# Four softmax-attention stages of a two-block fp32 transformer forward: the transposes of a step issued ahead of the scores two steps later, and the VectorE order rewritten

## The chip, the cores and the metric

One NeuronCore of one Trainium2 chip. The time is device microseconds of one launch, and the number compared is the median over runs. TensorE is called PE below, VectorE DVE, ScalarE ACT and SyncE SP.

## The reference, cut to what matters

Two small transformers run one after the other on 256 tokens of width 1024. Each has two layers, so there are four attention stages, and after each of them comes a mixture of experts. What the change touches is masked or plain softmax attention:

```
def _masked_softmax(s, mask):
    s = jnp.where(mask, s.astype(jnp.float32), NEG_INF)
    p = jnp.where(mask, jnp.exp(s - jnp.max(s, axis=-1, keepdims=True)), 0.0)
    return p / jnp.maximum(jnp.sum(p, axis=-1, keepdims=True), 1e-30)
...
        s = jnp.einsum('cbhqd,cbhkd->cbhqk', qb, k) * scale      # diff
        p = _masked_softmax(s, mask)
        a = p[0] - lam_full * p[1]
        return jnp.einsum('bhqk,bhkv->bhqv', a.astype(v.dtype), v)
...
        sc = jnp.einsum('bqkgd,bskd->bkgqs', qb, k) * scale       # gqa
        pr = jax.nn.softmax(sc.astype(jnp.float32), axis=-1).astype(v.dtype)
        return jnp.einsum('bkgqs,bskd->bqkgd', pr, v)
```

The other two stages are `nsa` (for each head a selected and a windowed softmax, which with 256 tokens are both causal over all keys, plus a small compressed part) and `mla`.

## The kernel before, in words

Every engine has its program written out by hand, and they meet at semaphores only. The four attention stages share one function per engine, each called `attention(name)`. A stage is a list of steps; a step is two score maps of 256 x 256: 8 steps in `diff`, 16 in `nsa`, 4 in `mla`, 8 in `gqa`. Step n passes through these parts:

- `scores(n)` on PE (lines 962 to 967 for the causal stages, 972 for the others): two PSUM banks, b and b+1, with b alternating by parity of n. It waits for `exp_done` of step n-2, which had the same banks.
- `neg_max(n)` on DVE (L1849 and L1850, or L1852, then L1854): row maxima from PSUM, times -scale. It waits for `scores(n)`.
- `exps(n)` on ACT (L1540): four exponentials into SBUF, with row sums. It waits for `neg_max(n)`.
- `normalise(n)` on DVE (L1859 first, then L1861 to L1866 in `diff`, L1871 and L1876 in the others): it waits for `exps(n)`.
- `transposes(n)` on PE (L832): three, six or eight 128 x 128 blocks. It waits for `normalise(n)`.
- `move(n)` on ACT (L1550 to L1554): the transposed blocks from PSUM to SBUF.
- `values(n)` on PE (L1000 and L1003, and L1011 for the compressed part of `nsa`; L1016 in the others): it waits for `move(n)`, and for its output bank, of which there are two, used in turn (`o_bank`).
- `outputs(n)` on DVE (L1882): the output bank to SBUF, which frees the bank.

Each engine takes its parts in the order in which they are written, and a part that waits holds up all behind it on that engine. PE's order before is S0 S1, then for each i: S(i+2), T(i), V(i-1) (S scores, T transposes, V values). DVE's is M0 M1, then for each i: N(i), M(i+2), O(i-2) (M neg_max, N normalise, O outputs). ACT's is E(i), move(i-1).

In `diff` and `nsa` some steps also carry a piece of another matrix product, `ada_other` (L930, 64 matmuls), right behind `values`: after steps 0 to 5 in `diff`, after steps 1, 5, 9 and 13 in `nsa`. It takes the next output bank in turn, and ACT's `ada_row` (L1465) empties it, queued behind `move`. So `values(1)` of `diff` waits for `outputs(0)`, `values(2)` for `outputs(1)`, and so on.

Weights come in through a ring of 12 slots of 1 MB, loaded by SP in the order of use; a load waits until the slot's last user is done. The mixtures of experts that follow the attention stages live on this stream.

Of the kernel before, what the change touches and what calls it, by code (L numbers as in the profile page):

```python
# [127 lines left out]
def program(nc, A, out):  # L128

    ctx = ExitStack()  # L130
    with ctx:
        sems = {}

        def S(name):
            if name not in sems:
                sems[name] = ctx.enter_context(nc.semaphore(name))
            return sems[name]
# [495 lines left out]
        def p_of(x):  # L633
            return soft[x["kind"]][x["n"] % 2].rearrange("p (u n) -> p u n", u=2)
# [4 lines left out]
        def stat(x, what):  # L639
            a = ("max", "bias", "sum", "coef").index(what)  # L640
            return mx[:, x["n"] % 2, 4 * a:4 * a + 4]
# [183 lines left out]
        def _(pe):  # L825
# [5 lines left out]
            def tr(dst, src, k=P):  # L831
                return nc.tensor.transpose(dst, src, ident[0:k, 0:k])  # L832
# [102 lines left out]
            def o_bank(user):  # L935
                if user >= 2:
                    pe.wait_ge(S(users[user - 2][0]), users[user - 2][1])
                return user % 2

            def ada_other(x):  # L940
                ada_part(ADA_FIRST + x, ps[:, o_bank(o_user["ada", x]), 0:T])
# [9 lines left out]
            def attention(name):  # L951
                xs = st_span[name]
                ada = ADA_STEP.get(name, ())

                def scores(x):

                    n, b = x["n"], 2 + 2 * (x["n"] % 2)
                    if n >= 2:
                        pe.wait_ge(S("exp_done"), n - 1)
                    if x["causal"]:  # L960
                        for u, (q, k, _) in enumerate(x["pairs"]):
                            mmul(ps[:, b + u, 0:P], q[:, 0:P], k[:, 0:P], start=True, stop=False, skip_group_check=True)
                        for u, (q, k, _) in enumerate(x["pairs"]):
                            mmul(ps[:, b + u, P:P + T], q[:, P:T], k, start=False, stop=False, skip_group_check=True)
                        for u in range(2):
                            for o0 in (0, T):
                                last = mmul(ps[:, b + u, o0:o0 + P], identb[:, :], trib[:, :], start=False,
                                            stop=o0 == T, skip_group_check=True)
                    else:
                        for tt in range(TT):  # L970
                            for u, (q, k, _) in enumerate(x["pairs"]):
                                last = mmul(ps[:, b + u, T * tt:T * tt + T], q[:, P * tt:P * tt + P], k,
                                            start=True, stop=True, skip_group_check=True)
                    last.then_inc(S("s_done"), 1)

                def transposes(x):
                    n, p = x["n"], p_of(x)
                    pe.wait_ge(S("p_ready"), n + 1)
                    if x["kind"] == "diff":
                        if n >= 2:  # L980
                            pe.wait_ge(S("pt_ready"), n - 1)
                        for i in range(3):
                            last = tr(ps[:, 6 + n % 2, P * i:P * i + P], p[:, 1, P * i:P * i + P])
                    else:
                        if n >= 1:
                            pe.wait_ge(S("pt_ready"), n)
                        for u in range(2):
                            for i, blk_ in enumerate([0, 1, 2] if x["causal"] else [0, 2, 1, 3]):
                                last = tr(ps[:, 6 + u, P * i:P * i + P], p[:, u, P * blk_:P * blk_ + P])
                    last.then_inc(S("t_done"), 1)  # L990
# [30 lines left out]
                scores(xs[0])  # L1021
                scores(xs[1])
                for i, x in enumerate(xs):
                    if i + 2 < len(xs):
                        scores(xs[i + 2])
                    transposes(x)
                    if name == "nsa" and i == 0:
                        pe.wait_ge(S("pc_ready"), 1)
                        b = o_bank(o_user["pc"])
                        for g in range(2):  # L1030
                            for tt in range(TT):
                                last = tr(ps[:, b, T * g + P * tt:T * g + P * tt + P],
                                          PC[:, tt, 8 * g:8 * g + 8, :].rearrange("p h n -> p (h n)"))
                        last.then_inc(S("pct_mm"), 1)
                    if i >= 1:
                        values(xs[i - 1])
                        if i - 1 in ada:
                            ada_other(ADA_X[name] + ada.index(i - 1))
# [731 lines left out]
        def _(dve):  # L1770
# [3 lines left out]
            def link(ins):  # L1774

                chain[0] += 1
                ins.then_inc(S("dve_chain"), 1)
                dve.wait_ge(S("dve_chain"), chain[0])
# [63 lines left out]
            def attention(name):  # L1842
                xs = st_span[name]

                def neg_max(x):
                    n, b, m = x["n"], 2 + 2 * (x["n"] % 2), stat(x, "max")
                    dve.wait_ge(S("s_done"), n + 1)
                    if x["causal"]:
                        V.tensor_reduce(m[:, 0:2], ps[:, b:b + 2, 0:P], AX, ALU.max)  # L1849
                        link(V.tensor_reduce(m[:, 2:4], ps[:, b:b + 2, P:P + T], AX, ALU.max))  # L1850
                    else:
                        link(V.tensor_reduce(m.rearrange("p (t u) -> p u t", t=TT),  # L1852
                                             ps[:, b:b + 2, :].rearrange("p u (t n) -> p u t n", t=TT), AX, ALU.max))
                    V.tensor_scalar(stat(x, "bias"), m, -x["scale"], None, ALU.mult).then_inc(S("nm_ready"), 1)  # L1854

                def normalise(x):
                    p, r = p_of(x), stat(x, "coef")
                    dve.wait_ge(S("exp_done"), x["n"] + 1)
                    link(V.reciprocal(r, stat(x, "sum")))  # L1859
                    if x["kind"] == "diff":  # L1860
                        link(V.tensor_tensor(r[:, 1:4:2], r[:, 1:4:2], coef[:, 0:2], ALU.mult))  # L1861
                        for tt, cols in enumerate((slice(0, P), slice(P, P + T))):
                            last = V.tensor_scalar(p[:, 0, cols], p[:, 0, cols], r[:, 2 * tt:2 * tt + 1], None, ALU.mult)
                        link(last)
                        for tt, cols in enumerate((slice(0, P), slice(P, P + T))):
                            last = V.scalar_tensor_tensor(p[:, 1, cols], p[:, 1, cols], r[:, 2 * tt + 1:2 * tt + 2],  # L1866
                                                          p[:, 0, cols], ALU.mult, ALU.add)
                    else:
                        if x["coef"] is not None:
                            r3 = r.rearrange("p (t u) -> p t u", t=TT)  # L1870
                            link(V.tensor_tensor(r3, r3, x["coef"], ALU.mult))  # L1871
                        for tt, cols in enumerate((slice(0, P), slice(P, P + T)) if x["causal"] else
                                                  (slice(0, T), slice(T, 2 * T))):
                            w = cols.stop - cols.start
                            rb = r[:, 2 * tt:2 * tt + 2].rearrange("p (u o) -> p u o", o=1).to_broadcast([P, 2, w])
                            last = V.tensor_tensor(p[:, :, cols], p[:, :, cols], rb, ALU.mult)  # L1876
                    last.then_inc(S("p_ready"), 1)

                def outputs(x):
                    if x["last"]:  # L1880
                        dve.wait_ge(S("v_done"), x["n"] + 1)
                        V.tensor_copy(x["out"], ps[:, o_user[x["n"]] % 2, 0:T]).then_inc(S("o_evac"), 1)  # L1882

                neg_max(xs[0])
                neg_max(xs[1])
                for i, x in enumerate(xs):
                    normalise(x)
                    if i + 2 < len(xs):
                        neg_max(xs[i + 2])
                    if i >= 2:  # L1890
                        outputs(xs[i - 2])
                for x in xs[-2:]:
                    outputs(x)
                dve.wait_ge(S("o_evac"), o_after[name])

# [477 lines left out]
```

## Time and profile before

| | us |
|---|---|
| median of 3 runs | 2516.19 |
| lowest, highest | 2514.74, 2520.56 |
| the profiled execution, its time | 2520.56 |
| its span in the trace | 2518.8 |
| its mean granted PE clock | 0.851 of full speed |

| engine | busy us | share of the span | instructions |
|---|---|---|---|
| PE matmul | 1900.0 | 75% | 13131 |
| PE weight load | 1201.3 | 48% | 13131 |
| DVE | 434.9 | 17% | 978 |
| ACT | 398.7 | 16% | 815 |

The shares are averages over stages with different limits. PE's matmul rows have modelled ends and overlap one another, so a distance is best taken from start to start.

### The profile page before, as it was taken

The page shows a single profiled execution, that of the slowest core. Times are in us where ns is not written, and L with a number is a line of the kernel's source. Part 1 is how long each engine was busy: PE and PEld are TensorE (multiplying, and loading weights), DVE is VectorE, ACT ScalarE, POOL GpSimd, SP SyncE. Part 2 cuts the span into 40 slices and gives each one's busy share as a digit, 9 for nine tenths or more (in the row PEclk, how much of TensorE's full clock was granted, in tenths as well). Part 3 has the DMA queues.
Part 4 walks back from the last instruction along what each step waited for, and adds up shares of the span by engine and source line. Part 5 has one row for each costly group of instructions (what it writes and reads, how often), then busy time and mean ns, then how long its engine had stood idle before and what let it go on. Part 6 is the DMA issues. An engine that isn't in the chain of part 4 may idle for free.

```text
span 2518.8 us, 30631 instructions
## 1 busy us (share of the span) xinstructions
PE 1900.0 (75%) x13131; PEld 1201.3 (48%) x13131; DVE 434.9 (17%) x978; ACT 398.7 (16%) x815; POOL 0.6 (0%) x5
## 2 busy tenths in 40 slices
PE   6988888879987788697875767665698757575665
PEld 4857555557575455475761414121386514141222
DVE  2232211112622011104220101000115200000001
ACT  2031211112522011114020101000113301010001
POOL 0000000000000000000000000000000000000000
PEclk8998899988988899897688878787789878787877
DMA  9674799986527999941019999999930299999993
GB/s 356 204 283 169 292 420 420 407 270 233 185 101 285 420 420 420 358 151 50 18 66 398 414 418 414 417 421 422 346 117 34 70 423 410 422 410 422 421 422 135
DMA packets 187061, 759.87 MB, mean 302 GB/s; under 512 B 28045, under 2 KB 95545, under 8 KB 109241
## 3 DMA queue, kind: packets, MB, share of 16 engines
q1 hardware_dynamic: 186220, 756.34, 76.0%
q8 instruction: 98, 1.61, 0.3%
q10 hardware_dynamic: 716, 1.72, 0.2%
q14 instruction: 27, 0.21, 0.0%
HBM read 826.16 MB, written 1.05 MB: 328 GB/s over the span
## 4 chain that ended last, share of the span: by engine, by line
PE 50%; DMA 36%; DVE 7%; ACT 3%; SPq 2%; issue 2%; ACTq 0%; POOLq 0%; DVEq 0%
DMA ring<-in_w 21%; PE ps L849 18%; DMA ring<-in_moe_w_up 14%; PE ps L1224 6%; PE ps L1136 5%; PE ps L1247 3%; PE ps L832 2%; PE ps L920 2%; PE ps L930 2%; PE ps L1107 2%; PE ps L1060 1%; SPq L785 1%; PE ps L1256 1%; PE ps L1122 1%; PE ps L861 1%
## 5 line engine op out<-in xcount | busy, mean ns | idle before, releaser
L1224 PE MATMUL ps<-ring,ptb 128*32 128x512 f32 x2048 | 313.7, 772 | 214.9 <-DMA ring<-in_w 207.3
L1224 PEld LDWEIGHTS ps<-ring,ptb 128*32 128x32 f32 x2048 | 87.6, 136 | 435.5 <-issue 433.2
L1247 PE MATMUL ps<-ring,kT 128*32 128x512 f32 x1024 | 159.1, 783 | 76.5 <-DMA ring<-in_w 76.4
L849 PE MATMUL ps<-xT,ring 128*128 128x256 f32 (+2 forms) x640 | 145.7, 390 | 17.5 <-DVE yT L2098 9.5
L849 PEld LDWEIGHTS ps<-xT,ring 128*128 128x128 f32 (+2 forms) x640 | 120.4, 189 | 42.8 <-DVE yT L2098 11.1
L1136 PE MATMUL ps<-ring,yT 128*32 128x256 f32 x1536 | 98.6, 415 | 48.5 <-DMA ring<-in_moe_w_up 38.6
L1247 PEld LDWEIGHTS ps<-ring,kT 128*32 128x32 f32 x1024 | 41.2, 138 | 186.3 <-issue 185.3
L1136 PE MATMUL ps<-ring,vt 128*32 128x256 f32 x1536 | 99.6, 418 | 35.8 <-DMA ring<-in_moe_w_up 32.9
L849 PE MATMUL ps<-oT,ring 128*128 128x256 f32 x512 | 113.1, 383 | 3.8 <-DVE oT L1830 1.6
L849 PE MATMUL ps<-hT,ring 128*128 128x256 f32 x480 | 109.4, 387 | 5.3 <-ACT hT L1494 5.3
L849 PEld LDWEIGHTS ps<-oT,ring 128*128 128x128 f32 x512 | 98.2, 192 | 18.2 <-DVE oT L1833 1.9
L849 PEld LDWEIGHTS ps<-hT,ring 128*128 128x128 f32 x480 | 92.3, 194 | 24.5 <-issue 11.1
L1136 PEld LDWEIGHTS ps<-ring,yT 128*32 128x32 f32 x1536 | 59.7, 119 | 91.2 <-issue 70.8
L2092 DVE TENSOR_TENSOR kT<-pb,ps 128x1024 f32<-128x1024 f32 x8 | 9.8, 1221 | 518.5 <-ACT pb L1634 518.5
L1136 PEld LDWEIGHTS ps<-ring,vt 128*32 128x32 f32 x1536 | 59.0, 120 | 78.9 <-issue 57.3
L1122 PE MATMUL ps<-Dp,oT 128*128 128x256 f32 x384 | 90.3, 391 | 6.2 <-DVE Dp L2025 6.2
L1146 PE MATMUL ps<-pn,qT 128*128 128x256 f32 x384 | 89.2, 385 | 1.8 <-ACT qT L1621 1.8
L1163 PE MATMUL ps<-ring,kT 128*32 128x512 f32 x768 | 87.4, 595 | 2.1 <-DVE kT L2046 2.1
L1634 ACT ACTIVATE pb<-ps 128x1024 f32<-128x1024 f32 x8 | 8.2, 1023 | 508.9 <-PE ps L1224 508.9
L1122 PEld LDWEIGHTS ps<-Dp,oT 128*128 128x128 f32 x384 | 74.0, 197 | 16.2 <-issue 6.4
L1146 PEld LDWEIGHTS ps<-pn,qT 128*128 128x128 f32 x384 | 71.0, 190 | 21.3 <-issue 12.6
L2044 DVE TENSOR_TENSOR kT<-pb,ps 128x256 f32<-128x256 f32 x24 | 10.1, 422 | 365.6 <-PE ps L1136 365.6
(392 smaller groups left out, 2005.1 us busy)
## 6 DMA issues: line engine op xcount, KB each, us to landing
ring<-in_w SPq DMA_DIRECT2D x384, 1024.0 KB, 20.7
ring<-in_moe_w_gate SPq DMA_DIRECT2D x96, 1024.0 KB, 13.6
ring<-in_moe_w_up SPq DMA_DIRECT2D x96, 1024.0 KB, 13.9
ring<-in_moe_w_down SPq DMA_DIRECT2D x96, 1024.0 KB, 10.5
ring<-in_ada_w SPq DMA_DIRECT2D x48, 1024.0 KB, 7.2
ring<-in_diff_w_in SPq DMA_DIRECT2D x12, 1024.0 KB, 12.1
ring<-in_w_o SPq DMA_DIRECT2D x8, 1024.0 KB, 7.4
ring<-in_ple_gate_w SPq DMA_DIRECT2D x8, 1024.0 KB, 21.2
```

The costliest lines, as they stand in the source:

```text
L785: sp.dma_start(ring[:, (n0 + s) % RING, :], w[l, 4 * i + (4 * groups[0] + j)][:, SLOT * kk:SLOT * kk + SLOT])\
L832: return nc.tensor.transpose(dst, src, ident[0:k, 0:k])
L849: last = mmul(o, l, r, start=start, stop=stop)
L920: last = mmul(ps[:, 2, 0:T], K("ones"), sq[:, T * c:T * c + T], start=(c == 0), stop=(c == C - 1))
L930: last = mmul(dst[32 * j:32 * j + 32, :], cpad[:, k, :], ada_view(n)[:, k % 2, T * j:T * j + T], start=(k == 0), stop=(k == C - 1))
L1107: last = mmul(ps[:, 4 + k // 4, P * (k % 4):P * (k % 4) + P], h_tokk[:, tt, k, :], Dg[:, tt, :], start=(tt == 0), stop=(tt == 1))
L1122: last = mmul(ps[:, bank + k % 4 // 2, T * (k % 2):T * (k % 2) + T], h_tokk[:, tt, k, :], Dp[:, tt, :], start=(tt == 0), stop=(tt == 1))
L1136: last = mmul(ps[32 * j:32 * j + 32, a, 0:ff], xs[:, k, s0 + 32 * j:s0 + 32 * j + 32], w[j][:, ff * k:ff * k + ff], start=(k == 0), stop=( ...
L1146: last = mmul(ps[:, 2 + c // 2, T * (c % 2):T * (c % 2) + T], Yg[:, P * c:P * c + P], Cgb[:, g % 2, :], start=(g == 0 and c % 2 == 0), sto ...
L1163: last = mmul(ps[32 * j:32 * j + 32, 6 + h, :], hidT[:, c, 32 * j:32 * j + 32], w[j][:, D * c + 512 * h:D * c + 512 * h + 512], start=(c = ...
L1224: last = mmul(ps[32 * j:32 * j + 32, 2 * a + h, 0:width], xg[:, k, 32 * j:32 * j + 32], w[j][:, ff * k2 + width * h:ff * k2 + width * h + ...
L1247: last = mmul(ps[32 * j:32 * j + 32, 6 + h, :], hidT[:, c, 32 * j:32 * j + 32], w[j][:, D * c2 + 512 * h:D * c2 + 512 * h + 512], start=(c ...
```

## The change

On PE `transposes(i)` is issued ahead of `scores(i+2)` instead of behind it. On DVE the loop is written anew: it issues `neg_max(i)`, `normalise(i-1)`, `outputs(i-3)`. Written out, DVE's order goes from

M0 M1 | N0 M2 | N1 M3 | N2 M4 O0 | N3 M5 O1 | N4 M6 O2 ...

to

M0 | M1 N0 | M2 N1 | M3 N2 O0 | M4 N3 O1 | M5 N4 O2 ...

The waits of each part, the instructions and their number are the same. ACT's order isn't changed.

```diff
@@ -1021,9 +1021,9 @@
                 scores(xs[0])
                 scores(xs[1])
                 for i, x in enumerate(xs):
+                    transposes(x)
                     if i + 2 < len(xs):
                         scores(xs[i + 2])
-                    transposes(x)
                     if name == "nsa" and i == 0:
                         pe.wait_ge(S("pc_ready"), 1)
                         b = o_bank(o_user["pc"])
@@ -1881,15 +1881,14 @@
-                neg_max(xs[0])
-                neg_max(xs[1])
                 for i, x in enumerate(xs):
-                    normalise(x)
-                    if i + 2 < len(xs):
-                        neg_max(xs[i + 2])
-                    if i >= 2:
-                        outputs(xs[i - 2])
-                for x in xs[-2:]:
+                    neg_max(x)
+                    if i >= 1:
+                        normalise(xs[i - 1])
+                    if i >= 3:
+                        outputs(xs[i - 3])
+                normalise(xs[-1])
+                for x in xs[-3:]:
                     outputs(x)
                 dve.wait_ge(S("o_evac"), o_after[name])
```

## Rows read from the trace of the kernel before

**Rows 1.** The chain that ended last, its shares by engine.
```profile
PE 50%; DMA 36%; DVE 7%; ACT 3%; SPq 2%; issue 2%; ACTq 0%; POOLq 0%; DVEq 0%
```

**Rows 2.** Windows: the four attention stages, then a stretch ahead of an expert stage.
```profile
core 0: us, PE busy (x) PEld busy (x) DVE busy (x) ACT busy (x) POOL busy (x), PEclk, DMA share, GB/s
134.70:186.70 52.00, 43.64 (x536) 27.13 (x536) 24.75 (x81) 20.79 (x81) 0.00 (x0) 0.93 0.83 308
628.90:704.30 75.40, 67.13 (x692) 42.74 (x692) 44.88 (x127) 40.67 (x151) 0.00 (x0) 0.94 0.49 180
1161.50:1182.80 21.30, 17.41 (x96) 12.44 (x96) 12.78 (x24) 11.48 (x36) 0.00 (x0) 0.92 0.10 42
1897.20:1930.20 33.00, 28.54 (x192) 18.38 (x192) 24.91 (x48) 22.86 (x72) 0.00 (x0) 0.89 0.00 1
...
735.00:765.00 30.00, 18.82 (x86) 17.09 (x86) 12.77 (x57) 12.91 (x20) 0.00 (x0) 0.65 0.00 0
```

**Rows 3.** Waits of PE in `diff`, then in `nsa`: total us, times, longest.
```profile
PE ps L1000 <- DVE oT L1882: 5.6, 4, 1.4
...
PE ps L1000 <- DVE oT L1882: 3.2, 3, 1.1
```

**Rows 4.** Timeline in `diff`: start, length, instruction, idle before it.
```profile
159.68 0.42 DVE L1882 COPY oT<-ps 128x256 f32<-128x256 f32 x1
...
160.25 0.67 PE L1000 MATMUL ps<-pb,vt 128*128 128x256 f32 x2 [1.40 <-DVE oT L1882]
```

**Rows 5.** Timeline of PE, then of DVE, in `nsa`, PE at full clock.
```profile
667.49 0.82 PE L832 MATMUL ps<-cst,hT 128*128 128x128 f32 x6
...
670.19 0.49 PE L962 MATMUL ps<-kT,qT 64*128 64x128 f32 x4
...
677.71 0.88 PE L832 MATMUL ps<-cst,hT 128*128 128x128 f32 x6 [0.34 <-DVE hT L1876]
...
671.48 0.42 DVE L1849 TENSOR_REDUCE mx<-ps 128x2 f32<-128x256 f32 x1 [0.90 <-PE ps L967]
...
672.62 0.17 DVE L1859 RECIPROCAL mx<-mx 128x4 f32<-128x4 f32 x1
...
676.22 0.17 DVE L1859 RECIPROCAL mx<-mx 128x4 f32<-128x4 f32 x1
```

**Rows 6.** Timeline at the start of `nsa`, PE at half clock.
```profile
635.12 0.80 PE L962 MATMUL ps<-kT,qT 64*128 64x128 f32 x4 [1.85 <-ACT hT L1540]
...
637.35 0.42 DVE L1849 TENSOR_REDUCE mx<-ps 128x2 f32<-128x256 f32 x1 [0.81 <-PE ps L967]
```

**Rows 7.** Timeline of PE, then of DVE, in `gqa`, half clock until 1908.
```profile
1904.36 1.69 PE L832 MATMUL ps<-cst,hT 128*128 128x128 f32 x8 [0.41 <-DVE hT L1876]
1905.98 2.08 PE L972 MATMUL ps<-kT,qT 64*128 64x256 f32 x8
...
1916.51 1.13 PE L972 MATMUL ps<-kT,qT 64*128 64x256 f32 x8
...
1920.91 1.09 PE L832 MATMUL ps<-cst,hT 128*128 128x128 f32 x8 [0.17 <-DVE hT L1876]
...
1924.01 1.09 PE L832 MATMUL ps<-cst,hT 128*128 128x128 f32 x8 [0.99 <-DVE hT L1876]
...
1908.10 1.22 DVE L1852 TENSOR_REDUCE mx<-ps 128x4 f32<-128x1024 f32 x1 [1.05 <-PE ps L972]
...
1917.69 1.23 DVE L1852 TENSOR_REDUCE mx<-ps 128x4 f32<-128x1024 f32 x1 [0.17 <-PE ps L972]
...
1919.03 0.42 DVE L1882 COPY oT<-ps 128x256 f32<-128x256 f32 x1
1919.36 0.17 DVE L1859 RECIPROCAL mx<-mx 128x4 f32<-128x4 f32 x1
```

**Rows 8.** Timeline of PE in `mla`, a step's scores.
```profile
1171.42 1.89 PE L972 MATMUL ps<-kT,qT 96*128 96x256 f32 x8
```

**Rows 9.** Windows at the start of `diff` (columns as in the second group).
```profile
134.00:140.00 6.00, 3.36 (x33) 2.08 (x34) 3.27 (x11) 4.48 (x16) 0.00 (x0) 1.00 0.56 178
140.00:146.00 6.00, 5.66 (x32) 3.95 (x34) 5.37 (x19) 3.22 (x14) 0.00 (x0) 0.50 0.00 0
```

## The prediction, made before the changed kernel ran

> **What bounds the kernel now.** I read the chain that ended last first. It is PE for half of its length and DMA for a third [rows 1]; the DMA part lies in the expert stages, where PE waits for weights. So I looked next, by windows, at the four attention stages that the change touches and at what stands between them and the next DMA-bound stage [rows 2]. They take 52.0, 75.4, 21.3 and 33.0 us, together 182 us of 2519, and PE is busy for 82% to 89% of each. In the stretch after `nsa`, ahead of its experts, the DMA share is 0.00: the ring is full and SP waits for slots to be used. The stretches ahead of the other three expert stages look alike. Therefore neither a gain nor a loss in an attention stage is taken up by the weight stream; it goes to the end of the kernel one for one.
>
> Inside a stage the table of waits names one true stall that the new order can remove. `values` waits for `outputs` (L1000 on L1882), 5.6 us in `diff` (four times 1.4) and 3.2 us in `nsa` (three times) [rows 3]. In the timeline `outputs` at 159.68 starts late because it is queued behind `neg_max` of a step whose scores PE has only just made, and `values` starts at 160.25 after 1.40 us of idleness [rows 4].
>
> **The change, part by part.** *DVE.* Written out, the new loop differs from the old one only in that O(i) stands ahead of M(i+4) instead of behind it. N(i) still stands ahead of M(i+2), and N(i+1) still behind it. So `outputs` no longer waits for fresh scores, and the 1.4 us stalls go.
>
> *PE.* T(i) waits for N(i). Before, S(i+2) ran in the time in which DVE did N(i), since it needs only the exponentials of step i. Now S(i+2) stands behind T(i), so it starts only when N(i) is done. On DVE N(i+1) is queued behind M(i+2), which waits for S(i+2). That closes a loop between two engines in which each waits for the other once per step:
>
> N(i) ends, T(i), S(i+2), M(i+2), N(i+1), T(i+1).
>
> V(i-1) lies in the shadow of M and N. ACT isn't in the loop: E(i+1) has its maxima from the iteration before.
>
> *`nsa`, full clock* [rows 5]. T takes 0.82. From the start of S to the start of M it is 671.48 - 670.19 = 1.29. From M to N it is 672.62 - 671.48 = 1.14. From N to the next T it is 677.71 - 676.22 = 1.49. The loop takes 4.74 us. Before, three iterations without the ada piece took 677.71 - 667.49 = 10.22, or 3.41 each, with one of the 1.1 us stalls in them. So an iteration costs 1.3 us more, its removed stall included. There are 16 steps, scores stand in iterations 0 to 13, and three of these (2, 6, 10) carry the ada piece, whose 64 matmuls fill the time in which DVE does M and N; I cost them at nothing at full clock. Eleven are left: 14.3 us.
>
> *`nsa`, half clock* [rows 6]. From S to M it is 637.35 - 635.12 = 2.23, and six transposes take some 1.27 by the ratio of the eight in `gqa` (1.69 to 1.09) [rows 7]. The loop takes 1.27 + 2.23 + 1.14 + 1.49 = 6.13, which is 2.7 more than before, and eleven make 30 us; the three ada iterations may add up to 2 us each, 6 us.
>
> *`gqa`* [rows 7]. At full clock: T 1.09, S to M 1917.69 - 1916.51 = 1.18, M to N 1919.36 - 1917.69 less the 0.33 that `outputs` takes there, or 1.34, and N to T 1920.91 - 1919.36 = 1.55. The loop takes 5.16. Six iterations wait in it; before, they took 1924.01 - 1904.36 = 19.65. The loss is 31.0 - 19.6 = 11.3 us. At half clock: 1.69 + (1908.10 - 1905.98) + 1.34 + 1.55 = 6.70, six make 40.2, and the loss is 20.5 us.
>
> *`mla`.* Two iterations wait in the loop. A step's scores take 1.89 [rows 8] where those of `gqa` take 1.13, so each costs 0.75 more than in `gqa`: (5.16 - 3.28 + 0.75) x 2 = 5.3, less some 1.8 that T(0) gains because it no longer stands behind a long S(2). That gives 3.5; at half clock the same working gives up to 7.
>
> *`diff`.* The ada pieces follow steps 0 to 5, so from then on the loop is hidden and the four stalls of 1.4 us are gained: -5.6 [rows 3]. Ahead of the first ada piece two iterations wait in the loop: T(1) comes later by what S and M cost behind T(0), and S(3) is now behind T(1). With the sizes of `nsa` that is 2 x 1.3 + 1.3 = 3.9 at full clock and 2 x 2.7 + 2.2 = 7.6 at half clock; PE is at half clock there already [rows 9]. The net lies between -1.7 and +2. I take 0.
>
> **The clock.** It decides between the two prices. In the first 6 us of `diff` PE was busy for 3.36 us, 56%, no gap in it longer than 2 us, and then the granted clock fell from 1.00 to 0.50 [rows 9]; in the stages as wholes PE was busy for 82% to 89% and the clock was 0.89 to 0.94 [rows 2]. In the new loop PE works for some 2.6 to 3.3 us of 4.74 in `nsa` and 3.1 of 5.16 in `gqa`, 55% to 70%, so near what went before the fall in `diff`. Once the clock is halved the same work fills more of a longer loop (some 80%), and that is like the stretches in which it was granted in full. So I expect it to go to and fro, and take the middle between the prices: `nsa` 11 x 2.0 + 2 = 24, `gqa` 16, `mla` 5, `diff` 0. The sum is 45 us; all at full clock 14.3 + 11.3 + 3.5 - 1.7 = 27, all at half 36 + 20.5 + 7 + 2 = 65. The profiled execution took 2520.6, so it would take 2565.6. The median of the runs is 4.4 lower, and for the median I say 2516.2 + 45 = 2561.
>
> The Trainium skill (TensorE: Matmul & The Clock Gate, the section on HAM oscillation) warns of idle gaps far longer than the 1.5 to 2 us that this loop leaves. By that rule the clock would stay at 2.4 GHz and the sum would be the 27 us of the full clock, 2543; the row above, with a fall after gaps under 2 us, speaks against it.
>
> **The rivals.** (a) *The clock stays at 2.4 GHz.* For it: `gqa` and `mla` ran at it in spite of idle gaps. Against it: the fall at 140 [rows 9]. It gives +27 to +34, 2543 to 2550. Chance 0.18.
> (b) *Half clock nearly throughout.* For it: each of these stages but `diff` begins at half clock or drops to it. Against it: the ada pieces and the fuller loop raise it again. +56 to +65, 2572 to 2581. Chance 0.13.
> (c) *Faster: only the removed stall counts.* The mechanism is `outputs` ahead of `neg_max`, in place of L1882; its price is 5.6 + 3.2 = 8.8 us [rows 3], giving 2507. It decides if the loop takes no longer than an iteration did before, 3.4 us in `nsa`; the sum of 4.74 speaks against that, since each of its terms is a distance in the rows. Chance 0.04.
> (d) *The loss is absorbed.* Where the ring isn't full, a late attention stage lets weights catch up. The DMA share of 0.00 [rows 2] speaks against it. Within a few us of 2516: chance 0.04.
> My forecast, a clock that goes to and fro, has 0.61 and gives +34 to +56, 2550 to 2572.
>
> **How the numbers follow.** A measurement of this kernel can tell some 0.2%, 5 us, from no change. Slower holds the forecast, (a) and (b): 0.92; faster is (c), 0.04; within 0.2% is (d), 0.04. For 8 times in 10 the range takes the forecast and most of (a) and (b): 2543 to 2579.
>
> **What would show it.** After the change: in `gqa` transposes start 5 to 6.7 us apart instead of 3.1 to 3.3; DVE waits for L972 and L967 before each `neg_max`, some 2 us a step, and PE waits for L1876 before each L832; the wait of L1000 on L1882 is gone; in `diff` ada pieces follow one another at 6.0 instead of 7.4 us; the stages take about 52, 99, 26 and 49 us; the granted clock in `nsa` and `gqa` is nearer to 0.75 than to 0.9; the expert stages are as long as before. I would be wrong if PE ran a step's scores in the shadow of `normalise` after all, or if the clock kept to one of its two levels.

## The result, and the profile after

The changed kernel is slower: 2574.19 us median (2570.55 to 2582.15, 4 runs) against 2516.35. The ratio is 1.0231, with a 95% interval from 1.0204 to 1.0259. The profiled execution has a span of 2572.4 us, 53.6 more than before. One launch of the warm starts further down, 2739.85 us at a granted clock of 0.70, fell into a slower state and is left out of their ratio; every ratio compares launches of the faster state.

The windows of the four attention stages of the kernel after, with the columns of [rows 2]:

```profile
core 0: us, PE busy (x) PEld busy (x) DVE busy (x) ACT busy (x) POOL busy (x), PEclk, DMA share, GB/s
135.60:191.50 55.90, 44.61 (x536) 26.98 (x536) 24.85 (x80) 20.89 (x81) 0.00 (x0) 0.91 0.75 279
630.30:734.90 104.60, 84.25 (x692) 50.33 (x692) 45.14 (x127) 41.93 (x150) 0.00 (x0) 0.79 0.37 133
1191.10:1220.40 29.30, 20.22 (x97) 14.72 (x97) 12.88 (x24) 11.72 (x36) 0.00 (x0) 0.77 0.07 30
1930.80:1983.90 53.10, 36.32 (x193) 23.87 (x193) 25.29 (x48) 23.55 (x72) 0.00 (x0) 0.78 0.00 1
```

Taken from the first scores of a stage to the first matmul behind it, a little finer than the windows, `diff` went from 52.0 to 55.9 us, `nsa` from 75.5 to 104.6, `mla` from 21.3 to 29.2 and `gqa` from 33.0 to 53.1. DVE and ACT are busy for the same time as before. PE's granted clock in the last three was 0.89 to 0.94 before and is 0.77 to 0.79 now. The four differences make +61; 7 us came back between the stages (last section).

The loop itself, in the timeline of `gqa` after, PE first and then DVE:

```profile
1957.86 1.83 PE L832 MATMUL ps<-cst,hT 128*128 128x128 f32 x8 [1.93 <-DVE hT L1876]
1959.62 2.02 PE L972 MATMUL ps<-kT,qT 64*128 64x256 f32 x8
1961.57 1.08 PE L1016 MATMUL ps<-pb,vt 128*64 128x256 f32 x8
1964.58 1.73 PE L832 MATMUL ps<-cst,hT 128*128 128x128 f32 x8 [1.93 <-DVE hT L1876]
...
1956.51 1.29 DVE L1876 TENSOR_TENSOR hT<-hT,mx 128x512 f32<-128x512 f32 x2
1957.72 0.42 DVE L1882 COPY oT<-ps 128x256 f32<-128x256 f32 x1
1961.69 1.22 DVE L1852 TENSOR_REDUCE mx<-ps 128x4 f32<-128x1024 f32 x1 [3.56 <-PE ps L972]
1962.95 0.17 DVE L1854 TENSOR_SCALAR mx<-mx 128x4 f32<-128x4 f32 x1
1963.03 0.17 DVE L1859 RECIPROCAL mx<-mx 128x4 f32<-128x4 f32 x1
1963.23 1.29 DVE L1876 TENSOR_TENSOR hT<-hT,mx 128x512 f32<-128x512 f32 x2
```

Read it as a relay. `normalise` ends, and transposes start at 1957.86. Scores follow at 1959.62. DVE, idle for 3.56 us, starts `neg_max` at 1961.69 and `normalise` at 1963.03. The next transposes start at 1964.58, after 1.93 us in which PE had nothing. The loop is 6.72 us; before, an iteration took 3.28 on average (19.65 for six [rows 7]). One more thing is to be seen: transposes (1.83) and scores (2.02) run mostly at half clock, 1.09 and 1.13 being their lengths at full clock, while `values` (1.08) runs at full clock. The granted clock was 0.55 from 1957.86 to 1959.62, 0.53 to 1961.57, and 1.00 from there to 1964.58, through `values` and the idle gap. The other iterations of `gqa` that have scores two steps later look much the same.

In `nsa`, the transposes of steps 7 to 11:

```profile
682.60 0.87 PE L832 MATMUL ps<-cst,hT 128*128 128x128 f32 x6
...
687.32 0.87 PE L832 MATMUL ps<-cst,hT 128*128 128x128 f32 x6 [1.86 <-DVE hT L1876]
...
692.85 0.88 PE L832 MATMUL ps<-cst,hT 128*128 128x128 f32 x6 [0.52 <-DVE hT L1876]
...
697.57 0.87 PE L832 MATMUL ps<-cst,hT 128*128 128x128 f32 x6 [1.86 <-DVE hT L1876]
...
706.11 0.87 PE L832 MATMUL ps<-cst,hT 128*128 128x128 f32 x6
```

The distances are 4.72, 5.53, 4.72, and 8.54 with an ada piece. The full-clock loop was forecast at 4.74. In the iteration of 5.53 scores and `values` ran largely at half clock (0.54 from 688.12 to 690.12, 0.64 from there to 692.30), and PE's gap ahead of the next transposes shrank to 0.52.

In `diff`, the last ada piece and the table of waits of PE:

```profile
180.59 1.07 PE L930 MATMUL ps<-ring,cpad 128*32 128x256 f32 x16
...
182.81 1.07 PE L930 MATMUL ps<-ring,cpad 128*32 128x256 f32 x16 [1.16 <-DMA ring<-in_ada_w]
...
185.37 1.07 PE L930 MATMUL ps<-ring,cpad 128*32 128x256 f32 x16 [1.48 <-DMA ring<-in_ada_w]
...
187.95 1.07 PE L930 MATMUL ps<-ring,cpad 128*32 128x256 f32 x16 [1.51 <-DMA ring<-in_ada_w]
```

```profile
PE ps L832 <- DVE hT L1866: 6.6, 2, 3.7
PE ps L930 <- DMA ring<-in_ada_w: 4.2, 3, 1.5
```

The wait of L1000 on L1882 [rows 3] is gone, and in its place PE waits for weights. This wait was not in the prediction.

### The profile page after: what moved, and what is told of

Same layout as the page of the kernel before. It is cut to its first block, busy times and chain, and to the rows that moved or that the text cites. A ratio compares the mean times of both kernels' runs of the same rounds, so it can differ in the third digit from the quotient of the medians.

```text
span 2572.4 us, 30631 instructions
## 1 busy us (share of the span) xinstructions
PE 1925.1 (75%) x13131; PEld 1211.5 (47%) x13131; DVE 435.7 (17%) x978; ACT 401.3 (16%) x815; POOL 0.6 (0%) x5
## 4 chain that ended last, share of the span: by engine, by line
PE 50%; DMA 35%; DVE 8%; ACT 3%; SPq 2%; issue 2%; ACTq 0%; POOLq 0%; DVEq 0%
DMA ring<-in_w 21%; PE ps L849 18%; DMA ring<-in_moe_w_up 14%; PE ps L1224 6%; PE ps L1136 5%; PE ps L832 3%; PE ps L1247 3%; PE ps L1107 2%; PE ps L920 2%; PE ps L930 1%; SPq L785 1%; PE ps L1060 1%; PE ps L1256 1%; PE ps L972 1%; PE ps L1122 1%
## 5 line engine op out<-in xcount | busy, mean ns | idle before, releaser
L1224 PE MATMUL ps<-ring,ptb 128*32 128x512 f32 x2048 | 327.7, 802 | 205.5 <-DMA ring<-in_w 198.1
L1247 PE MATMUL ps<-ring,kT 128*32 128x512 f32 x1024 | 144.5, 719 | 82.4 <-DMA ring<-in_w 82.4
L1136 PE MATMUL ps<-ring,yT 128*32 128x256 f32 x1536 | 104.5, 433 | 47.4 <-DMA ring<-in_moe_w_up 39.1
L1136 PE MATMUL ps<-ring,vt 128*32 128x256 f32 x1536 | 95.5, 405 | 35.8 <-DMA ring<-in_moe_w_up 34.1
L1163 PE MATMUL ps<-ring,kT 128*32 128x512 f32 x768 | 87.4, 595 | 2.1 <-DVE kT L2045 2.1
L1146 PEld LDWEIGHTS ps<-pn,qT 128*128 128x128 f32 x384 | 71.0, 190 | 21.3 <-issue 12.6
L832 PE MATMUL ps<-cst,hT 128*128 128x128 f32 x216 | 42.0, 350 | 42.5 <-DVE hT L1876 35.6
```

The lines of the kernel that those rows point to most:

```text
L1136: last = mmul(ps[32 * j:32 * j + 32, a, 0:ff], xs[:, k, s0 + 32 * j:s0 + 32 * j + 32], w[j][:, ff * k:ff * k + ff], start=(k == 0), stop=( ...
L1146: last = mmul(ps[:, 2 + c // 2, T * (c % 2):T * (c % 2) + T], Yg[:, P * c:P * c + P], Cgb[:, g % 2, :], start=(g == 0 and c % 2 == 0), sto ...
L1163: last = mmul(ps[32 * j:32 * j + 32, 6 + h, :], hidT[:, c, 32 * j:32 * j + 32], w[j][:, D * c + 512 * h:D * c + 512 * h + 512], start=(c = ...
L1224: last = mmul(ps[32 * j:32 * j + 32, 2 * a + h, 0:width], xg[:, k, 32 * j:32 * j + 32], w[j][:, ff * k2 + width * h:ff * k2 + width * h + ...
L1247: last = mmul(ps[32 * j:32 * j + 32, 6 + h, :], hidT[:, c, 32 * j:32 * j + 32], w[j][:, D * c2 + 512 * h:D * c2 + 512 * h + 512], start=(c ...
```

## The experiments

Each ratio is taken against the kernel before on the same chip, 2518.65 us for the first four experiments and 2519.95 for the last four.

**PE's edit alone.**

```diff
                 for i, x in enumerate(xs):
+                    transposes(x)
                     if i + 2 < len(xs):
                         scores(xs[i + 2])
-                    transposes(x)
```

> The kernel before with PE's edit alone (transposes ahead of scores); DVE's order is the old one. My theory: PE's order closes the loop N, T, S, M, N, so this alone costs what the whole change cost, some 58 us, and a little more, since O now stands behind M in that loop: 0.33 us for each of some 12 outputs, and the 1.4 us stalls of diff come back (which there only take the place of the wait for the last ada piece). 2516 + 58 + 4 to 6 = 2578 to 2580. Rival, DVE's rewritten loop is what costs: within 5 us of 2516.

Measured: 2592.64 us, ratio 1.0291 (1.0275 to 1.0306). The stages take 58.5, 110.0, 30.6 and 55.4 us. So PE's order carries the whole loss, and DVE's edit takes something off it. Without that edit `outputs` lies inside the loop, as these rows of `gqa` show, between `neg_max` and `normalise`:

```profile
1976.19 1.23 DVE L1852 TENSOR_REDUCE mx<-ps 128x4 f32<-128x1024 f32 x1 [3.80 <-PE ps L972]
1977.44 0.17 DVE L1854 TENSOR_SCALAR mx<-mx 128x4 f32<-128x4 f32 x1
1977.52 0.42 DVE L1882 COPY oT<-ps 128x256 f32<-128x256 f32 x1
1977.86 0.17 DVE L1859 RECIPROCAL mx<-mx 128x4 f32<-128x4 f32 x1
```

The expected 2578 to 2580 was missed: `outputs` in the loop was priced at 4 to 6 us, and the stages show 12 over the changed kernel (2.6, 5.4, 1.4 and 2.3). The remainder up to the 15 us between the ratios was not traced.

**DVE's edit alone.** PE's order is that of before; DVE's loop is the new one.

> The kernel before with DVE's edit alone (outputs ahead of neg_max); PE's order is the old one. My theory: the waits of values for outputs go, 3.2 us in nsa; in diff the 5.6 us are mostly not gained, because the last ada piece then meets the ring, whose last slot for it landed about 36 us after the first piece began in the changed kernel; I expect 1 to 2 us there. 2516 - 4.5 = 2512, with gqa and mla as before. Rival, the ring doesn't bind: 2516 - 8.8 = 2507.5. Rival, DVE's rewritten loop costs the time: about 2574.

Measured: 2516.30 us, ratio 0.9984 (0.9975 to 0.9993), 2 to 6 us faster. `nsa` gained 3.7 us (71.8), `diff` 1.9 (50.1), `mla` nothing and `gqa` 0.5. The table of waits in `diff` of this kernel shows where the 5.6 us [rows 3] went:

```profile
PE ps L930 <- DMA ring<-in_ada_w: 3.9, 4, 1.5
```

The ada pieces before it followed one another at 5.77 us instead of 7.40, and the last one then stood before an empty ring. The last quarter of its weights was used 35.8 us after the first piece began (181.31 and 145.47); in the changed kernel it was 36.3 us (187.95 and 151.69). There the last three quarters of a piece, 1 MB each, start 2.56 to 2.58 us apart, each behind a wait for DMA; at that pace the 4 MB of a piece take some 10.3 us (an estimate), and the pieces ask for them every 5.8 to 6.0 us once the stalls are gone. From 155 to 189 the DMA engines of the changed kernel were busy throughout (share 1.00 to 1.04, 389 to 408 GB/s), so nothing was left to catch up with; the slots that were full at the start of the stage had covered the first pieces. So the stream sets the end of `diff` as soon as the stalls are out of the way, and most of the gain turned into a new wait.

**Extra matmuls in the idle time of the loop.** To the changed kernel, in `nsa`, `mla` and `gqa`:

```diff
                     if i >= 1:
                         values(xs[i - 1])
+                    if name != "diff" and i + 2 < len(xs) and (i < 1 or i - 1 not in ada):
+                        pe.wait_ge(S("pt_ready"), x["n"] + 1)
+                        for _ in range(5 if name == "gqa" else 4):
+                            mmul(ps[:, 7, 0:T], ident, cst[:, 0:T], start=True, stop=True, skip_group_check=True)
+                    if i >= 1:
                         if i - 1 in ada:
                             ada_other(ADA_X[name] + ada.index(i - 1))
```

`pt_ready` says that `move` of this step is done. In these stages the next transposes wait for it too, because they use the same PSUM banks.

> The changed kernel, and in nsa, mla and gqa four or five extra 128x256 matmuls into a free bank behind values of each step that has scores two steps later and no ada piece; their results are never read. They fill the idle time of PE in the loop, and wait only for what the next transposes wait for anyway. If the half clock is what makes the loop longer than its full-clock sum: the granted clock in these stages goes to 0.9 or more, gqa's loop falls from 6.7 to 5.2 us (9 us in six iterations), mla's by some 2.5 us twice, nsa gains 8 to 12, and the time is 2550, give or take 5, less time for more work. Rival, the clock is a by-product and the loop is bound by the waits alone: no gain, 2574 or some us more.

Measured: 2564.12 us, ratio 1.0169 (1.0151 to 1.0187), that is 0.6% of the time before, some 15 us, below the changed kernel (10 us between the two medians), with more work on PE. The windows of the last three stages:

```profile
634.48:730.42 95.94, 90.53 (x781) 60.17 (x781) 45.12 (x127) 41.89 (x150) 0.00 (x0) 0.91 0.40 142
1187.59:1214.87 27.28, 22.13 (x113) 16.39 (x113) 12.88 (x24) 11.72 (x36) 0.00 (x0) 0.87 0.08 32
1927.03:1973.51 46.48, 41.74 (x253) 29.87 (x253) 25.29 (x48) 23.56 (x72) 0.00 (x0) 0.92 0.00 1
```

The clock is 0.87 to 0.92 where it was 0.77 to 0.79, and `nsa`, `mla` and `gqa` gained 8.7, 2.0 and 6.6 us. The timeline of `gqa`:

```profile
1946.24 1.04 PE L832 MATMUL ps<-cst,hT 128*128 128x128 f32 x8
1947.21 1.14 PE L972 MATMUL ps<-kT,qT 64*128 64x256 f32 x8
1948.27 1.08 PE L1016 MATMUL ps<-ptb,vt 128*64 128x256 f32 x8
1949.29 2.42 PE L1040 MATMUL ps<-cst 128*128 128x256 f32 x10
1951.55 1.04 PE L832 MATMUL ps<-cst,hT 128*128 128x128 f32 x8
```

The loop takes 5.31 us, of which the extra matmuls (L1040) fill what was idle; the forecast for full clock was 5.16. The half clock thus accounts for at least 1.4 of the 6.7 us, and the loop for the other 2.0 over the 3.28 of before. The expected 2550 was not reached: each stage still starts at half clock (0.50 from 634.5 to 645 in `nsa`, where the first extra matmuls come at 648.03), and the extra matmuls are a little longer than the gap, so that PE no longer waits ahead of L832.

**DVE's order with `normalise(i+1)` ahead of `neg_max(i+2)`**, in the changed kernel:

```diff
-                for i, x in enumerate(xs):
-                    neg_max(x)
-                    if i >= 1:
-                        normalise(xs[i - 1])
+                neg_max(xs[0])
+                neg_max(xs[1])
+                normalise(xs[0])
+                for i in range(1, len(xs)):
+                    normalise(xs[i])
                     if i >= 3:
                         outputs(xs[i - 3])
-                normalise(xs[-1])
+                    if i + 1 < len(xs):
+                        neg_max(xs[i + 1])
                 for x in xs[-3:]:
                     outputs(x)
```

> The changed kernel with DVE issuing normalise(i+1) ahead of neg_max(i+2), so that the loop between PE and DVE is opened at another place. Then S(i+2) and T(i+1) may both run ahead, but DVE waits out the exponentials between M and N: M, E, N, M, or 1.14 + 1.75 + 1.45 = 4.3 us in nsa against 3.4 before and 4.7 in the changed loop, and 1.34 + 1.9 + 1.5 = 4.7 against 3.3 in gqa. At full clock +10 in nsa, +9 in gqa, +3 in mla, with some half clock on top: 2540 to 2555. Rival, the loss comes from PE's order as such, whatever DVE's order: 2574.

Measured: 2566.68 us, ratio 1.0188 (1.0170 to 1.0206); 2540 to 2555 was expected, and the whole time alone would not tell this from the rival's 2574. The stages do. `nsa` 88.9, `mla` 27.5 and `gqa` 46.5 us are all below the changed kernel: the loop of T, S, M, N is open, and another one, M, E, N, sets the pace, as expected. In `gqa` DVE now waits for ACT once per step:

```profile
1957.04 0.18 DVE L1859 RECIPROCAL mx<-mx 128x4 f32<-128x4 f32 x1 [2.00 <-ACT hT L1540]
...
1962.21 0.18 DVE L1859 RECIPROCAL mx<-mx 128x4 f32<-128x4 f32 x1 [2.00 <-ACT hT L1540]
```

Its period is 5.17 us where 4.7 was expected; 0.33 of the difference is `outputs`, which stands between N and M and was left out of that sum. What the expectation missed is `diff`, 69.4 us instead of 55.9: there the exponentials of step i+1 are queued on ACT behind `ada_row`. So `normalise(i+1)` waits for an ada piece, and `outputs`, which stands behind it, frees its bank late: PE waits 2.7 to 3.8 us ahead of `values` five times (L1000 on L1882, 14.5 us together). From the second piece on, the pieces follow at 10.3 to 10.6 us. `diff` ended 18 us later here than in the kernel before, and `nsa` began 18 us later (647.17 against 628.95).

**PE's edit in `gqa` alone**, in the kernel before:

```diff
                 for i, x in enumerate(xs):
+                    if name == "gqa":
+                        transposes(x)
                     if i + 2 < len(xs):
                         scores(xs[i + 2])
-                    transposes(x)
+                    if name != "gqa":
+                        transposes(x)
```

> The kernel before with PE's edit in gqa alone, DVE's order the old one. In the run with PE's edit alone gqa took 55.4 us against 33.1. If a late attention stage goes to the end one for one, the time is 2518 + 22 = 2540, and the other three stages are as before. Rival (d), the weight stream takes up a part of it: less than 15 us in the end with the same 55 us in gqa.

Measured: 2542.96 us, ratio 1.0096 (1.0082 to 1.0111). In the profiled execution `gqa` takes 52.5 us instead of 33.0 and the span grows by 20.9. The loss of `gqa` goes to the end in full; the weight stream takes up nothing. For `diff` the experiment before this one shows the same, and for `nsa` the last one does: with `nsa` 48 us longer `mla` began 457.5 us behind its end, 457.1 before. For the 8 us of `mla` no run tells.

**The old PE order in the first two iterations of `diff` alone**, in the changed kernel:

```diff
                 for i, x in enumerate(xs):
+                    ahead = name == "diff" and i < 2
+                    if ahead:
+                        scores(xs[i + 2])
                     transposes(x)
-                    if i + 2 < len(xs):
+                    if i + 2 < len(xs) and not ahead:
                         scores(xs[i + 2])
```

> The changed kernel with the old PE order in the first two iterations of diff alone, so that the first ada piece begins some 6 us earlier (145.5 instead of 151.7). If the last ada piece waits for the ring, and the ring's last load for it is 36 us behind the first piece wherever that begins, diff falls from 55.9 to 50.1 us, the wait for the ring stays at some 4 us, and the time is 6 us below that of the changed kernel: 2568. Rival, the loop goes on costing in the iterations with ada pieces: diff stays above 53 us.

Measured: `diff` 50.8 us instead of 55.9, with the first ada piece at 145.42 and still 4.0 us of waits for the ring:

```profile
PE ps L930 <- DMA ring<-in_ada_w: 4.0, 3, 1.5
```

So in `diff` the new order costs in its first two iterations only, 5.1 us. The whole time is 2574.01, ratio 1.0203 (1.0182 to 1.0225); the expected 2568 didn't come, and the interval overlaps that of the changed kernel, so end to end the 5 us aren't resolved. In the profiled execution the stretch from the end of `diff` to `nsa` took 443.0 us, 4.2 more than in the changed kernel; the last section shows that this stretch differs by as much between launches.

**Warm starts**, on top of DVE's edit alone:

```diff
                 scores(xs[0])
                 scores(xs[1])
+                for _ in range(6):
+                    mmul(ps[:, 7, 0:T], ident, cst[:, 0:T], start=True, stop=True, skip_group_check=True)
```

> The kernel with DVE's edit alone, and six matmuls of 128x256 whose result is never read behind the first two scores of each stage, where PE waits 1.8 us for the exponentials. If the half clock at the start of a stage can be avoided so: diff and gqa have a granted clock above 0.95 and gain some 1 us each (S and T of step 2 and 0 at full clock), nsa and mla less, 2512 to 2514 where DVE's edit alone gives 2516. Rival: the extra matmuls last into the next scores, or DVE and not PE sets the start: no change, or up to 2 us more.

Measured: 2512.69 us median of 12, ratio 0.9970 (0.9959 to 0.9980), the lowest median of the study. Against DVE's edit alone `mla` went from 21.3 to 20.5 at a clock of 1.00, `gqa` from 32.6 to 32.4 at 0.94 instead of 0.88, `nsa` stayed at 71.9, and `diff`, held by the ring, got 1.1 longer (51.3 against 50.1). So the expected clock above 0.95 and gain of 1 us in `diff` and `gqa` didn't come. The stages explain little of the difference to DVE's edit alone, whose interval meets this one: of the 8.3 us between the two profiled spans 5.7 lie between `mla` and `gqa` (708.7 us for 714.4), where nothing was changed. That the warm starts themselves gained 3 us is not shown.

**`values(i-1)` ahead of `scores(i+2)`**, in the changed kernel:

```diff
                 for i, x in enumerate(xs):
                     transposes(x)
-                    if i + 2 < len(xs):
-                        scores(xs[i + 2])
...
                     if i >= 1:
                         values(xs[i - 1])
-                        if i - 1 in ada:
-                            ada_other(ADA_X[name] + ada.index(i - 1))
+                    if i + 2 < len(xs):
+                        scores(xs[i + 2])
+                    if i >= 1 and i - 1 in ada:
+                        ada_other(ADA_X[name] + ada.index(i - 1))
```

> The changed kernel with values(i-1) ahead of scores(i+2) on PE. In my account values lies in the shadow of M and N and is no part of the loop; put ahead of the scores it becomes one, so the loop grows by its length and by what the clock then loses: in gqa from 6.7 us by 1.0 at full clock to 2.0 at half, 7.7 to 8.7, in nsa by 0.8 to 1.6 in the eleven iterations without an ada piece, in mla by 1 to 2 twice. 2574 + 9 + 13 + 3 = 2599, between 2590 and 2608. Rival, the price is for the sum of PE's work in whatever order: no change, 2574.

Measured, in two launches: 2605.91 us, ratio 1.0344 (1.0324 to 1.0364), with `nsa` at 123.7, `mla` at 32.8 and `gqa` at 62.0 us. The loops of `gqa` that hold `values` take 7.7 to 8.8 us, where 7.7 to 8.7 was expected. PE does the same work; only what lies between one `normalise` and the next has grown. That is the loop as described, and not the sum of PE's work.

## Why the prediction was right, and which terms were off

The direction, the mechanism and the range held: 2561 forecast, 2543 to 2579 the range, 2574 measured. The size was under-rated, for 2574 lies outside the band of the forecast itself (2550 to 2572) and in that of rival (b). The stages lost 61 us where 45 were summed: `diff` 3.9 for 0, `nsa` 29.1 for 24, `mla` 7.9 for 5 and `gqa` 20.0 for 16. That 7 us came back between the stages, which no step of the prediction had, brought the time nearer to the forecast than its terms were; this is luck.

*The loop.* Right in its order and in its full-clock terms: 4.72 us measured in `nsa` where 4.74 was worked out, at most 5.31 with a full clock in `gqa` for 5.16. The 6.70 for half clock met 6.5 to 6.7 by two errors that cancel: its 1.69 for the transposes was read where the clock was still 0.77 at first (1904.36 to 1905.00), and wholly at half clock eight of them take 1.97 (1937.94 in the changed kernel), six 1.54 and not 1.27; on the other hand a part of the transposes and scores in these loops ran at full clock. DVE's wait ahead of each `neg_max` was forecast at some 2 us a step and is 3.56 in `gqa` and 3.3 on average in `nsa`. Its membership was shown by taking parts in and out: `outputs` in it made it longer (PE's edit alone), `values` in it longer still, and with `normalise` ahead of `neg_max` it opened and another loop came. The eleven loops of `nsa` cost 22 in the forecast. Measured, transposes 0 to 2 take 12.4 us for 6.3, and the three groups of three 46.1 for 30.7: together 21.5. This mixes loops of 4.7 us with some of 5.2 to 6.3, so the middle between the two prices served well here.

*The clock.* That it would go to and fro was right, and the extra matmuls show that it is a cause of time, not a by-product. Its size was under-rated: I took the middle between the two prices. In `gqa` it fell at the same place in each loop, on transposes and scores, which are in the loop, and rose for `values`, which isn't. So `gqa` cost 20.0, its half-clock price (20.5), for the 16 that I took, and `mla` 7.9, above its half-clock bound of 7, for the 5. A mean clock of 0.78 says nothing of which instructions ran at which level.

*The ada iterations of `nsa`.* I took 2 us for all. The starts of the transposes show 8.5 us for each of three, against 6.9 before. PE has almost no gap in them; in all three the scores run at half clock (2.0 to 2.1 us for 1.2), and transposes or `values` in part. The last iteration (no scores, an ada piece of 5.27 us at a clock partly halved) took 9.0 for 5.8. Together 8 us. This is the term most under-rated.

*`diff`.* I took 0 and it was +3.9. The terms for the start (3.9 to 7.6 forecast, 5.1 measured) were right, and the four stalls did go. What failed is the step that counted their 5.6 us as gained: I had checked that the ring is full between the stages and not whether it keeps pace inside `diff`, whose DMA share of 0.83 stands in [rows 2]. Pieces at 6.0 us need their 4 MB faster than it comes (some 10.3 us), and PE waited 4.2 us for the last. DVE's edit alone shows the same.

*One for one to the end.* Right for the stages: PE's edit in `gqa` alone lengthened that stage by 19.4 us and the span by 20.9, and `diff` 18 us longer moved `nsa` by 18.

*The rivals.* (a) is shown not to hold by the clock of 0.77 to 0.79, and the run with extra matmuls comes near to what it would look like. The price of (b) came true for `gqa` and `mla`, not for `nsa`, though its clock did not: a mean of 0.78 is not half clock nearly throughout. (c) is refuted by PE's edit alone, and its price by the ring: DVE's edit by itself gained some 4 us of 8.8. (d) is refuted by PE's edit in `gqa` and by what follows the longer stages of the other runs.

The Trainium skill (TensorE: Matmul & The Clock Gate, the section on a second HAM failure mode) describes PE idling briefly between groups of matmuls often enough that the clock goes to and fro between its two levels. The trace agrees, with gaps of 1.93 us in a loop of 6.7 and a granted clock between 0.53 and 1.00 in it. The section on HAM oscillation of the same page of the Trainium skill, weighed in the prediction, speaks of longer gaps; here the measurement decides, and the clock fell in loops without them.

## What to carry to other kernels

When two engines feed each other, write down for each engine what is queued between one hand-over and the next: every part between them adds to a loop, and a part that can run without waiting belongs ahead of a part that waits, as the scores did. A stall that is removed is gained only if nothing arrives just behind it; look for the stream that feeds the same stage, not only for slack between the stages. If a stage will leave PE idle in each iteration, price the loop at either clock, and look in the trace at which parts ran at which level: the low clock cost time where it fell on parts of the loop, as in `gqa`.

## What the runs showed of the hardware that was not expected

The clock kept step with a loop. In `gqa` of the changed kernel it was halved, mostly, for the same two parts of each iteration, transposes and scores, six times over, and full or nearly full for `values`; why is not shown. The length of the gap alone doesn't tell the level behind it. In `nsa` a gap of 1.86 us stands ahead of L832 six times; four times the transposes behind it run at full clock (0.87 to 0.89), once they take 1.04 and once 1.28. In `gqa` a gap of 1.93 us stands there three times, and the transposes behind it take 1.73 to 1.92, where 1.09 is full clock.

The clock also fell where PE had no gap. At the start of the stage behind `mla` PE works through products of 16 rows and of 1 row (L1266 and L1268) one right behind the other. Before, the clock fell amid them at 1184.3, 1.4 us behind the first; in the changed kernel, where the stage begins 37.5 us later, it was full for the 3.5 us that these rows cover:

```profile
1182.87:1184.30 1.43, 1.43 (x7) 1.24 (x8) 0.00 (x0) 0.00 (x0) 0.00 (x0) 1.00 0.00 0
1184.30:1189.00 4.70, 4.16 (x11) 2.74 (x9) 0.00 (x0) 0.51 (x2) 0.00 (x0) 0.52 0.00 0
```

```profile
1220.37:1223.90 3.53, 3.53 (x16) 2.84 (x16) 0.00 (x0) 0.00 (x0) 0.00 (x0) 1.00 0.02 5
```

From the end of `mla` to the projection behind that stage it took 59.7 us before and 56.2 after, which is half of the 7 us that came back; that the clock is the reason is not shown. The other half lies between the end of `diff` and `nsa`, 442.2 us before and 438.8 after. That is a difference between launches: the kernel with extra matmuls has the same program as the changed one up to `nsa`, and there the stretch took 442.8.
